# FFN products of a hybrid encoder layer by Strassen's scheme on seeded PSUM banks

### Which function is being tuned?

```python
x = x + (g_a * y_attn + g_c * y_conv) @ w_o[l]
x = x + memory_cross_attention(rms_norm(x, g_cross[l]), rms_norm(mem, g_mem[l]), w_cq[l], w_ckv[l], w_co[l])
# ---- SwiGLU channel mixer ----
hf = rms_norm(x, g_ffn[l])                       # D_MODEL 2048, D_FF 5632 = 44 blocks of 128
x = x + (jax.nn.silu(hf @ w_gate[l]) * (hf @ w_up[l])) @ w_down[l]
return rms_norm(x, g_final)
```

### Which lines change?

Blocks of the FFN's matrices are paired, and each 2x2 block product (two output blocks, two halves of the tokens, two halves of the contraction) is done with seven products of half length instead of eight, in the order M1, M5, M6, M2, M7, M3, M4. Sums of weight blocks (four per unit, bf16, VectorE) and of `h` or `a` (VectorE) are the operands. Intermediate results are not added at the end but seeded: ScalarE copies M1's bank into bank B, and M6 accumulates on it; VectorE adds M5 (copied to SBUF by ScalarE) to B and writes it into bank C, on which M3 accumulates. `h` is now normalised in place before the products, ahead of the first unit. The first gate/up pair of blocks and the last down group stay plain. Down groups become (6, 6, 8, 8, 8, 8), a down piece holds two output blocks, the weight ring has five buffers, and some keys and values of the first pass are kept aside and put back, since their place holds the weight sums.

```diff
-FGROUPS = (15, 15, 14)
+FGROUPS = (6, 6, 8, 8, 8, 8)
-NBUF = 6
+NBUF = 5
+STEPS = ("M1", "M5", "M6", "M2", "M7", "M3", "M4")
+    # tensor program
+    def step(quad, name):
...
+        if name == "M1":
+            pe.wait_ge("w", p1)
+            out = take("A", *quad)
+        elif name == "M5":
+            pe.wait_ge("ws", *quad, 1)
+            out = take("E", *quad)
+            reserve("B", *quad)
+            reserve("C", *quad)
+        elif name == "M6":
+            pe.wait_ge("ws", *quad, 2)
+            pe.wait_ge("seed1", *quad)
+            out = m.bank(b.bank[("B",) + quad])
+        elif name == "M2":
+            pe.wait_ge("seed1", *quad)
+            out = m.bank(b.bank[("A",) + quad])
+        elif name == "M7":
+            pe.wait_ge("ws", *quad, 3)
+            pe.wait_ge("seed2", *quad)
+            out = m.bank(b.bank[("B",) + quad])
+        elif name == "M3":
+            pe.wait_ge("ws", *quad, 4)
+            pe.wait_ge("seed2", *quad)
+            out = m.bank(b.bank[("C",) + quad])
+        else:
+            pe.wait_ge("w", p2)
...
+            out = m.bank(b.bank[("B",) + quad])
...
+            mm = e.matmul(out, w[:, k, :], rhs[:, k, :], start=k == 0 and name in ("M1", "M5"), stop=k == n - 1, skip_group_check=True)
     def ffn(it):
...
+        first_unit(it)
+        for unit in SEVEN:
...
+            for name in STEPS:
+                for quad in quad_keys(it, unit):
+                    step(quad, name)
...
+    # vector program
+    def normalise(it, hf, c):
...
+        e.scalar_tensor_tensor(m.hT[:, hf, c, :], m.xT[:, hf, c, :], m.gain(2, c), m.rstd[:, hf, :], ALU.mult, ALU.mult)
+    def weight_sums(quad, x):
...
+            e.tensor_tensor(s1, a21, a22, ALU.add).then_inc(*dve.tick("ws", *quad, 1))
...
+            e.tensor_tensor(s2, s1, a11, ALU.subtract).then_inc(*dve.tick("ws", *quad, 2))
...
+            e.tensor_tensor(a21, a11, a21, ALU.subtract).then_inc(*dve.tick("ws", *quad, 3))
...
+            e.tensor_tensor(s4, a12, s2, ALU.subtract).then_inc(*dve.tick("ws", *quad, 4))
+    def seed2(quad):
...
+        bank = product("M6", *quad, bank="B")
+        dve.wait_ge("v5", *quad)
+        e.tensor_tensor(m.bank(b.bank[("C",) + quad]), bank, m.v5[:, v5_place(quad)[0], :], ALU.add).then_inc(*dve.tick("seed2", *quad))
+    def seven_products(unit, it, after):
...
+        if kind == "gate":
+            seed2(quad)
...
+            c22(quad)
...
+            weights_of_next(1, 2, 3, 4)
+        elif kind == "up":
+            seed2(quad)
+            gate_times_up(it, fg, i, 0, "a11", product("M2", *quad, bank="A"), ("A",) + quad)
+            c22(quad)
+            weights_of_next(1, 2)
+            gate_times_up(it, fg, i, 1, "a12", product("M3", *quad, bank="C"), ("C",) + quad)
+            if fg != LASTG:
+                for x in (3, 1, 2):
+                    a_sums(it, fg, i, x)
+            gate_times_up(it, fg, i, 2, "a21", product("M4", *quad, bank="B"), ("B",) + quad)
+            if fg != LASTG:
+                a_sums(it, fg, i, 4)
+            weights_of_next(3, 4)
+        else:
...
+            for quad in both:
+                seed2(quad)
+            add("M2", "A", 0, 0)
+            add("M7", "B", 1, 1)
+            weights_of_next(1, 2)
+            add("M3", "C", 1, 0)
+            weights_of_next(3)
+            add("M4", "B", 0, 1)
+            weights_of_next(4)
+    # scalar program
+    def seed1(quad):
...
+        bank = product("M1", *quad, bank="A")
+        e.activation(m.bank(b.bank[("B",) + quad]), bank, AF.Copy).then_inc(*act.tick("seed1", *quad))
+    def v5(quad):
...
+        e.activation(m.v5[:, place, :], bank, AF.Copy).then_inc(*act.tick("v5", *quad, empties=("E",) + quad))
+    # gpsimd program
+                    e.tensor_tensor(x, x, m.v5[:, v5_place(quad)[0], :], ALU.add).then_inc(*pool.tick("x3p", it, fg, 1, c))
```

More of the change, by code:

```diff
@@ L53, in piece_keys @@
     for fg in range(len(FGROUPS)):
-        for c in range(16):
-            lst.append(("down", fg, c))
+        for p in range(8):
+            lst.append(("down", fg, p))
     return lst
@@ L173, with ffn_units, unit_no, blocks_of @@
 CO = [(hf, c) for hf in range(2) for c in range(16)]
-CO_RING = SquareRing([(hf, "dve" if c % 4 == 1 else "pool") for hf, c in CO], 8)
+CO_RING = SquareRing([(hf, "dve" if c % 3 == 1 else "pool") for hf, c in CO], 8, closed=(15,))
+POOL_NORM = (2, 5, 8, 11, 14)
+DVE_NORM = [c for c in range(16) if c not in POOL_NORM]
 LAST_RING = SquareRing([(hf, "dve" if c % 2 else "pool") for hf, c in CO], 4, closed=(15,))
+STEPS = ("M1", "M5", "M6", "M2", "M7", "M3", "M4")
 NEXT_RING = SquareRing([(hf, "pool") for c, hf in PAIR], 2)
 FINAL_RING = SquareRing([(hf, "dve") for c, hf in PAIR], 2)
+def ffn_units():
+    lst = []
+    for fg, nb in enumerate(FGROUPS):
+        for i in range(nb // 2):
+            lst += [("gate", fg, i), ("up", fg, i)]
+        if fg < LASTG:
+            lst += [("down", fg, pp) for pp in range(4)]
+    return lst
+UNITS = ffn_units()
+SEVEN = UNITS[2:]
+def unit_no(it, unit):
+    return it * len(UNITS) + UNITS.index(unit)
+def blocks_of(unit):
+    kind, fg, i = unit
+    return FSTART[fg] + i, FSTART[fg] + i + FGROUPS[fg] // 2
+def quads_of(unit):
+    return (0, 1) if unit[0] == "down" else (0,)
+def quad_keys(it, unit):
+    return [(it,) + unit + (q,) for q in quads_of(unit)]
+def quads(it):
+    return [quad for unit in SEVEN for quad in quad_keys(it, unit)]
+def out_blocks(quad):
+    p = 2 * quad[3] + quad[4]
+    return 2 * p, 2 * p + 1
+def v5_place(quad):
+    order = quads(0) if quad[0] == 0 else quads(0) + quads(1)
+    n = order.index(quad)
+    return n % 2, (order[n - 2] if n >= 2 else None)
+def v5_read(quad):
+    it, kind, fg, i, q = quad
+    if kind == "gate":
+        return ("c22",) + quad
+    if kind == "up":
+        return ("a22", it, fg, i)
+    return ("x3p", it, fg, 1, out_blocks(quad)[1])
+def added_before(it, fg, hf, c):
+    if fg == 0:
+        return ("x2", it, hf, c)
+    return ("x3p" if fg - 1 < LASTG and hf == 1 and c % 2 else "x3", it, fg - 1, hf, c)
 class Memory:
@@ L381, in attend @@
                         pe.wait_ge("k", 0, g, 2)
+                    if it and n < 2:
+                        pe.wait_ge("k back", g)
                     out = take("S", it, u, h)
@@ L612, in cross @@
             outputs(1, q)
-    def ffn(it):
[L615 to L637, removed]
-                    spent()
[L639 to L652, removed]
@@ new lines, in first_unit @@
+    def first_unit(it):
+        ws = []
+        for kind in ("gate", "up"):
+            for j in blocks_of((kind, 0, 0)):
+                ws.append((kind, j, columns_of(kind, j)))
+        out = [take("plain", it, kind, j, 0) for kind, j, _ in ws]
+        for k in range(16):
+            for (kind, j, w), bank in zip(ws, out):
+                pe.wait_ge("h3", it, 0, k)
+                mm = e.matmul(bank, w[:, k, :], m.hT[:, 0, k, :], start=k == 0, stop=k == 15)
+                if k == 15:
+                    mm.then_inc(*made("plain", it, kind, j, 0))
+        token_sums(("RX", it, 1), ring_parts("co", it, CO_RING, 1))
+        for pair in (ws[0:2], ws[2:4]):
+            out = [take("plain", it, kind, j, 1) for kind, j, _ in pair]
+            for k in range(16):
+                for (kind, j, w), bank in zip(pair, out):
+                    pe.wait_ge("h3", it, 1, k)
+                    mm = e.matmul(bank, w[:, k, :], m.hT[:, 1, k, :], start=k == 0, stop=k == 15)
+                    if k == 7 and kind == "up" and j == pair[1][1]:
+                        mm.then_inc(*made("first half", it))
+                    if k == 15:
+                        mm.then_inc(*made("plain", it, kind, j, 1))
+            spent(2)
@@ new lines, in ffn, with last_h, last_ready, last_weights @@
+    def ffn(it):
+        first_unit(it)
+        for unit in SEVEN:
+            kind, fg, i = unit
+            if kind == "down":
+                for q in quads_of(unit):
+                    piece(it, "down", fg, 2 * i + q)
+            else:
+                for j in blocks_of(unit):
+                    piece(it, kind, j)
+            for name in STEPS:
+                for quad in quad_keys(it, unit):
+                    step(quad, name)
+        half = FGROUPS[LASTG] // 2
+        def last_h(hf, k):
+            return m.aT[:, hf if k < half else 2 + hf, k % half, :]
+        def last_ready(hf, k):
+            return ("a1%d" if k < half else "a2%d") % (hf + 1), it, LASTG, k % half
+        def last_weights(p):
+            return weights("down", LASTG, p)[:, 0:piece_elems(("down", LASTG, p))].rearrange("p (k c) -> p k c", c=128)
+        if it + 1 < NT:
+            for p in range(8):
+                w = last_weights(p)
+                for x in range(2):
+                    project([("last", it, 2 * p + x, hf) for hf in range(2)], w, last_h, last_ready, KC=2 * half, k0=2 * half * x)
+                spent()
+        else:
```

(141 more changed lines are left out.)

539 lines of the change are left out of this document (310 added, 229 removed).

### What does the profiler show before the change?

The page is one execution under the profiler, slowest core; times in us unless marked ns, Lnnn a source line. Parts: engine busy times, 40 slices in busy tenths (PEclk is TensorE's granted clock), DMA queues, the critical chain, the costliest instruction groups (busy, mean ns, idle before and its releaser), DMA issues.

```text
span 3653.3 us, 46852 instructions; the slowest of 8 cores (3613.0 to 3653.3 us)
## 1 busy us (share of the span) xinstructions
PE 3545.5 (97%) x16942; PEld 1642.8 (45%) x16942; DVE 1240.9 (34%) x1977; ACT 700.9 (19%) x1353; POOL 1005.3 (28%) x1092
## 2 busy tenths in 40 slices
PE   6899999999999999999999999999999999999997
PEld 3455444444344444444454444444434444444443
DVE  5754333326111111211666633332441121111125
ACT  3333111136100000000322421112440000000012
POOL 4554100024221122022545520001242202211223
PEclk8999999997799999999999999999879999999998
DMA  7544544552344444444764455447415544444568
GB/s 178 80 72 87 104 76 76 107 116 44 58 75 76 77 79 85 78 75 76 155 149 86 68 91 77 76 76 147 61 29 89 77 76 77 75 76 77 78 94 177
DMA packets 107359, 322.43 MB, mean 88 GB/s; under 512 B 12032, under 2 KB 16512, under 8 KB 107136
## 3 DMA queue, kind: packets, MB, share of 16 engines
q0 software_dynamic: 73872, 263.26, 45.4%
q1 hardware_dynamic: 33264, 56.19, 5.2%
HBM read 565.85 MB, written 16.78 MB: 159 GB/s over the span
## 4 chain that ended last, share of the span: by engine, by line
PE 93%; DVE 2%; issue 1%; POOL 1%; ACT 1%; DMA 1%; SPq 0%; DVEq 0%; ACTq 0%; POOLq 0%
PE ps L332 86%; PE ps L627 2%; PE ps L590 2%; PE ps L348 1%; PE ps L356 1%; PE ps L399 1%; PE ps L392 0%; PE ps L365 0%; PE ps L383 0%; POOL arena L1494 0%; DMA arena<-xT 0%; DMA arena<-wp 0%; DVE arena L684 0%; ACT arena L1215 0%; POOL arena L1528 0%
## 5 line engine op out<-in xcount | busy, mean ns | idle before, releaser
L332 PE MATMUL ps<-arena 128*128 128x512 bf16 x14656 | 3204.9, 381 | 12.5 <-DVE arena L975 5.3
L332 PEld LDWEIGHTS ps<-arena 128*128 128x128 bf16 x14656 | 1440.1, 98 | 1757.7 <-issue 103.7
L1318 POOL DMA_DIRECT2D arena<-wp x512 | 281.4, 550 | 2099.5 <-PE ps L332 1954.9
L975 DVE TENSOR_TENSOR arena<-ps,arena 128x512 bf16<-128x512 f32 x176 | 121.7, 691 | 975.4 <-POOL arena L1494 975.4
L1249 ACT ACTIVATE arena<-arena 128x512 f32<-128x512 f32 x176 | 110.8, 629 | 1536.5 <-DVE arena L971 1536.4
L892 DVE TENSOR_TENSOR arena<-ps,arena 128x512 f32<-128x512 f32 x320 | 210.7, 685 | 552.0 <-PE ps L332 534.9
L1494 POOL TENSOR_TENSOR arena<-arena 128x512 f32<-128x512 f32 x176 | 223.4, 1269 | 267.0 <-ACT arena L1249 265.7
L1192 ACT ACTIVATE arena<-arena 128x512 f32<-128x512 f32 x128 | 85.4, 714 | 550.2 <-DVE arena L876 374.4
L1330 POOL TENSOR_TENSOR arena<-arena 128x512 f32<-128x512 f32 x133 | 174.3, 1318 | 48.9 <-ACT arena L1045 41.9
L1045 ACT ACTIVATE arena<-arena 128x512 f32<-128x512 f32 x256 | 155.4, 621 | 154.0 <-DVE arena L892 123.4
L1358 POOL TENSOR_SCALAR arena<-arena 128x384 bf16<-128x384 f32 (+1 forms) x128 | 151.6, 1194 | 15.7 <-DVE arena L732 15.5
(11 more groups left out here) (105 smaller groups left out, 1438.7 us busy)
## 6 DMA issues: line engine op xcount, KB each, us to landing
arena<-wp POOLq DMA_DIRECT2D x400, 512.0 KB, 5.6
arena<-xT SPq DMA_DIRECT2D x128, 256.0 KB, 11.1
arena<-wp POOLq DMA_DIRECT2D x64, 480.0 KB, 5.3
arena<-wp POOLq DMA_DIRECT2D x48, 448.0 KB, 7.2
outT<-arena SPq DMA_DIRECT2D x64, 256.0 KB, 3.5
arena<-cs SPq DMA_DIRECT2D x4, 576.0 KB, 12.0
arena<-memT SPq DMA_DIRECT2D x16, 128.0 KB, 4.0
arena<-xT SPq DMA_DIRECT2D x16, 64.0 KB, 5.7
```

The source lines that it names most:

```text
L332: mm = e.matmul(out[i][:, 0:N], w[:, k0 + k, :], rhs(i, k), start=k == 0, stop=k == KC - 1)
L975: e.tensor_tensor(m.aT[:, j - FSTART[fg], hf, :], product("up", it, j, hf), s, ALU.mult).then_inc(*dve.tick("aT", it, j, hf, empties=("up" ...
L1318: e.dma_start(out=m.wb[:, i % NBUF, 0:ne], in_=d.wp[PIDX[pieces[i]], :, 0:ne]).then_inc(*event)
```

### What were the times without the change?

| | us |
|---|---|
| time, median of 3 (3620.64 to 4067.83) | 3637.27 |
| the profiled execution's own time | 3654.64 |
| its span on the slowest core | 3653.3 |
| TensorE busy | 3545.5 (97%), 16,942 products |
| VectorE busy | 1240.9 (34%) |
| ScalarE busy | 700.9 (19%) |
| GpSimd busy | 1005.3 (28%) |

### What was expected?

TensorE was taken to bound the kernel where the change acts: 960 products at 216 ns take 207 us off 3,637, and 93 us come back, giving 3,523; the forecast was 3,525 us, range 3,465 to 3,600.

### Faster or slower?

Change in run time: -3.3%.

| | before | after |
|---|---|---|
| time, median, us | 3637.31 (3620.64 to 4067.83) | 3542.41 (3502.28 to 3672.4) |
| ratio after to before, 95% interval | | 0.9667 (0.9585 to 0.9749) |
| span of the profiled core, us | 3653.3 | 3518.2 |
| products | 16,942 | 15,982 |
| TensorE / VectorE / ScalarE / GpSimd busy, us | 3545.5 / 1240.9 / 700.9 / 1005.3 | 3319.1 / 1938.7 / 872.5 / 967.4 |

The kernel is faster by 3.3%, inside the range and near the forecast of 3,525 us: run again later, the changed kernel took 3506.2 and 3506.4 us, beside 3620.6 to 3626.0 of the kernel before.

The account below looks back on a forecast made before the run.

Parts of the forecast that it names:

- the turn of the passes: Last down group between passes: it shrinks from 97 to 55 us while VectorE's 77 us stay, costing 22 us.
- the waits at the seeds: 16 short down units: VectorE's 10 to 12 us against 9.1 us of products, about 1.8 us lost each, 30 us.
- the handovers: Handovers and the shorter weight ring together: 15 us come back.
- Gate and up units hide VectorE's work: Gate and up pairs: VectorE's 11 to 18 us of PSUM operations and sums hide in TensorE's 24 us.
- Normalising ahead of the first unit: Before the first FFN unit: normalising h and its sums cost 8 us per pass, 16 in all.
- The end: Last down group at the kernel's end: VectorE's work stays, costing 10 us, where TensorE already idles.
- The strongest way to the other side: All 124 seven-product units wait 2.3 us at seeds: 285 us back, about 3,715 us; slower by over 2% had chance 0.11.

### Why was the prediction right?

The main cause of the measured 3.3%: TensorE bounds the FFN, and Strassen's scheme leaves it 960 of 8,448 FFN products fewer. The kernel before with just as many products fewer, and nothing else changed, took 3413.5 us instead of 3624.4 on the same chip: 211 us, where 960 products at the traced 216 ns had been put at 207. The changed kernel took about 3,506 us, so 92 to 93 us came back, where 93 had been forecast. That the sum is so near is partly luck: the turn of the passes was put 7 us too small, the waits at the seeds and the handovers 3 and 5 us too large, and two terms of the right size had the wrong reason. Where the time came back, by one core of each kernel with almost equal clock (0.981 and 0.975), from the starts of TensorE's groups:

| stretch, us | kernel before with fewer products | changed kernel | more |
|---|---|---|---|
| to the first pass's cross-attention output products | 869.6 | 872.5 | 2.9 |
| these and the plain first unit | 78.7 | 86.5 | 7.8 |
| rest of the FFN, to the token sums at the turn | 786.5 | 827.1 | 40.6 |
| second pass to its cross-attention output products | 787.2 | 794.2 | 7.0 |
| these and the plain first unit | 77.1 | 85.0 | 7.9 |
| rest of the FFN and the end | 807.3 | 832.8 | 25.5 |

Point by point:

- **Gate and up units hide VectorE's work (forecast: 11 to 18 us of it in 24).** Right. VectorE was busy for 466 of the 741 us of the seven-product units, and TensorE's waits there lay nearly all in the down units.
- **The 16 short down units (of a group of 6 blocks) lose 1.8 us each, 30 us, since VectorE's ten PSUM operations and eight sums fill them.** The size was nearly right and the reason wrong. The waits for ScalarE's copy of the first seed were 26.3 us in all; in the first pass 11.2 of some 13 us lay in the short units, nearly all of it six waits of 1.7 to 2.2 us. VectorE's rows do add up to 11.3 us per short unit (eight additions of 0.68 us, two seeds of 0.70, sums of 4.4 in all), inside the forecast's 10 to 12. But the sums of 384 columns cost 0.35 to 0.48 us, except for the first two, 1.03 us each, because GpSimd's addition of M5's copy to x ran at the same time. With that addition cut to 8 columns and VectorE's work unchanged the first sums took 0.36 us and the waits fell to 0.9 us; with all work done, but the sums put behind the additions from PSUM, the waits for seeds and sums fell from 27.2 to 2.0 us and the kernel took 3471.7 us. So it was an order of work, not an amount, and about 1% was to be had for it.
- **Normalising ahead of the first unit costs 8 us per pass.** 7.8 and 7.9 us against the kernel before with fewer products; again the reason had been VectorE's amount, and again one VectorE operation in each pass was held while GpSimd ran a row of seven: on the core of the table a normalisation for 8.8 us instead of 0.74 in the first pass, a sum of squares for 8.2 instead of 0.68 in the second. With five more normalisations per half on VectorE and none on GpSimd this stretch took 80 and 77.5 us, beside the 78.7 and 77.1 of the kernel with fewer products, and the kernel 3490.7 us.
- **The turn of the passes: VectorE's 77 us do not fit in 55, 22 us.** Right in kind, too small: the last group's 256 products took 84 us instead of 55, 29 more. VectorE was busy for 75 us of it. TensorE's waits for it were only 14 us, and the granted clock was 0.88, a mean of its two levels (1.2 and 2.4 GHz) over that stretch, where it had been 1.00 in the units and in the kernel before. The lower clock is not a cost beside VectorE's: three times in a row VectorE needed 12.95 us for a round in which TensorE does 32 products, 6.9 us at 216 ns, and was busy for 12.73 of 13 us, so by these rows VectorE set the pace. Part of its time was again waiting: in each of these rounds three conversions of the next x took 6.08 us beside four GpSimd additions and 1.26 us elsewhere.
- **The end, 10 us.** The last stretch costs 25.5 us more, 13.5 of them waits for the seeds, which leaves 12.
- **Handovers and the shorter weight ring, 15 us.** Less: 2.9 us at the start and 7.0 at the second pass's attention and projections were seen, and what they consist of was not followed; five buffers instead of six show no wait for weights in the seven-product units.
- **The strongest way to the other side, a wait of 2.3 us at the seeds of each of the 124 units.** It came to 29 waits on one core, none above 2.2 us.

The sums behind the additions and all normalising on VectorE, together, gave 3458 us, so 48 of the 92 us were not the price of the scheme. Of the 44 that stay, the turn is the largest part. VectorE is held there too, by the rows: its conversions of the next x take 476 ns at the median and 5,292 at the longest in that stretch. The cores differ in it. In the second profile of the changed kernel no conversion of one core took over 1.5 us, and its turn lasted 80 us; on the other seven one took 5.3 us, and the turn 83 to 86. So 3 to 5 us go with that one kind of hold; what all of it costs at the turn is open, since no run took GpSimd away there.

### What carries over to other kernels?

Price a change to fewer products by the traced time of one product, and test it by leaving out just so many from the old kernel: what is left between the two is the scheme's own cost, and it is worth finding. When VectorE's work is put beside TensorE's, ask for each operation with two inputs in SBUF, and for conversions within SBUF, what GpSimd does in that moment; put such operations where GpSimd idles, and operations from PSUM where it works. An operation that is held delays every emptying of a buffer behind it, and TensorE waits for that buffer and not for the slow operation, so look at what stands ahead of the emptying operation in its engine's order.

### What did the runs show of the hardware?

VectorE's bf16 sum of 512 columns with both inputs in SBUF took 0.41 us alone and 1.14 us on the mean where GpSimd added two SBUF tiles at the same time; its additions from PSUM, one input in SBUF, took 675 to 693 ns in all 320 cases, and 680 to 693 ns in the kernel where GpSimd's additions were made to run beside them. The Trainium skill, SBUF — State Buffer, section Who interferes with whom, says that a VectorE instruction with two SBUF inputs contends with a GpSimd instruction that reads SBUF, and one with at most one SBUF input outside the two-port modes doesn't; the traces of these two operations agree. The conversions at the turn read one SBUF tile (128x512, float32 to bf16) and were held as well, 6.08 us for three instead of 1.26; in which mode they run, no run here shows.

In the Trainium skill, the same page, section SBUF: two separate sides, whichever of the two operations starts first holds the shared pair for that whole instruction. Here a VectorE operation waited through several: 8.8 us, where it takes 0.74 alone, through seven GpSimd operations of 1.13 to 1.27 us each that followed one another without a gap. The measurement decides: a row of GpSimd operations can hold VectorE until the row ends. It need not: on one core of the changed kernel three conversions took 4.30 us beside a row of five GpSimd additions (7.58 us), and none of them over 1.5 us, while on the other seven cores one took 5.3 us. What decides between the two is not shown.
